# Attention scores as two fp32r products of 128 rows with a key's high and low parts side by side

## The chip, the cores and the metric

The kernel runs on one Trainium2 chip, on all 8 cores. Every core computes the whole block for its own 128 tokens; the cores exchange nothing. The time is the device time in microseconds of the slowest core.

## The reference

One layer of a hybrid encoder over 1024 tokens (a grid of 16 x 64) of width 1024, all in float32:

```python
u = rmsnorm(x); proj = u @ w_in          # q, k, v of 8 heads x 64; query, 2 gates, values, output gate of 4 heads x 128
q, k = rmsnorm(q) * qn_w, rmsnorm(k) * kn_w                  # over the 64 columns of a head
s = where(seen, q @ k.T / 8 + bias[head, row offset, column offset], -inf)   # window of 8 rows x 16 columns
y_na = softmax(s) @ v
y_hg = rmsnorm(gated_recurrence_forward + gated_recurrence_backward) * silu(g)
h = x + concat(y_na, y_hg) @ w_out
out = h + square(relu(rmsnorm(h) @ w_up)) @ w_down
```

## The kernel before, in words

The work is a list UNITS of projection units, one after the other on TensorE: gates of the recurrence (g4, g2, g1, oM, om), its values (hv), the queries (q, turned by tq), the queries of the recurrence (hq), the output gate (hg), eight units of keys k0 to k7, ten of window values v0 to v9 with the recurrence's output (o) and its transpose (mT) between them, four of the output projection (wo), and 16 pairs of the MLP (up, dn). A unit is 8 slices of the contraction, each with three fp32r products (lines 1311 to 1313): high times high, low times high, high times low. "High" is a value rounded to fp32r by a ScalarE copy, "low" the rest, by a subtraction. Weights come as panels of 1 MB, loaded by SP (line 577), ScalarE makes the high part (line 653), VectorE the low part in the place of the raw panel (line 557). The lists HI_BEFORE, LO_BEFORE and LO_AMID say ahead of which unit, or within which, each panel is split; every engine goes through UNITS in the same order and does what its lists name at each unit.

Behind each of the k and v units stand pieces of the attention, laid out by attention_slots(): `after` lists k0 to k7, then v0 to v9, and `at` gives each piece the place of a unit in it, which the text calls a slot. For a core's 128 queries and 576 keys of the window (two halves of 288, KHALF):
- "mean": VectorE scales unit k(i) into qk_raw (line 1103), ScalarE squares it (line 806), TensorE multiplies by a matrix of 1/64 in each head's block (line 1555), ScalarE makes the inverse root (lines 668 and 669), VectorE multiplies (line 1116, into kT). Unit k(i) is two heads (a pair, 64 rows each) by one half of the keys. The two tq units do the same for the queries, into q_pairs (line 1113). QK_UNITS are these ten units, numbered j.
- "score": step s is a pair of heads and one half of the keys. TensorE makes two fp32 products of 64 rows, one for each head, into the PSUM tile wide (line 1567). VectorE puts the mask into the bias (line 1125), subtracts and takes the row's minimum into probs and half_min (line 1134), and after the second half joins the minima (line 1139). The scores have the sign turned, so that the minimum is the maximum. ScalarE issues the load of the next pair's bias (line 819), once the mask of this step is done.
- "exp": two exponentials on ScalarE with their sums (line 825), once for each pair.
- "turn": five transposes of probs on TensorE (line 1583); the results are taken by ScalarE (line 829) and, the last, by VectorE (line 1144).
- "value": products with the window values (line 1595); "sums", "inverse" and "take" divide by the sums.

Eight score steps stand in slots 5, 6, 8, 9, 10, 11, 12, 13; the exponentials in 7, 9, 11, 13; the transposes of head h in slot h + 8; the mean of unit k(i) in slot i + 1. In one slot TensorE does a level of the recurrence (line 1543) first, in slots 1 to 7, then the pieces by the order mean, value, inverse, turn, score, last mean (that of k7, in slot 8). A step waits for the one before it: score(s) for the mask of step s - 1, a mean for the roots of the mean before it and for the transposes taken by VectorE until then (pT_dve), a transpose for its exponential. GpSimd has no work in this kernel.

The functions that the change touches:

Of the kernel before, what the change touches and what calls it, by code (L numbers as in the profile page):

```python
# [219 lines left out]
def hybrid_block(nc, w_first, panels, x_own, x_oth, x_win, x_rows, x_tok, consts, lev_masks, na_mask, na_bias, out):  # L220
    ctx = ExitStack()
    with ctx:
# [46 lines left out]
        half_min = place("half_min", [P, 2, NA_HEADS])  # L269
# [49 lines left out]
        kT = over("kT", [P, PAIRS, KEYS], w)  # L319
        bias_at = w[0]  # L320
        bias = over("bias", [P, 2, 2, KHALF], w)
# [4 lines left out]
        qk_raw = [over("qk_raw0", [P, KHALF], w)]  # L326
        qk_sq = [over("qk_sq0", [P, KHALF], lower), over("qk_sq1", [P, KHALF], upper)]
        w = [v_at, v_end]
        v_win = over("v_win", [P, 5, 512], w)
        q_pairs = over("q_pairs", [P, PAIRS, P], w)  # L330
        qk_raw.append(over("qk_raw1", [P, KHALF], w))
# [127 lines left out]
        heads_done, min_ready = sem("heads_done"), sem("min_ready")  # L459
# [42 lines left out]
        def pair_ready(p):  # L502

            return QK_UNITS.index(UNIT[("k", 2 * p + 1)]) + 1
# [62 lines left out]
        def _(sp):  # L567
# [44 lines left out]
            for n in range(5, len(PANELS)):  # L612
                if n in ROWS_BEFORE:
                    load_rows(ROWS_BEFORE[n])
                if n == WINDOW_BEFORE:

                    sp.wait_ge(proj_done, UNIT[("hv", 5)] + 1)
                    load_x(B_WIN)
                    sp.wait_ge(proj_done, UNIT[("hv", 6)] + 1)
                    load_x(B_WIN + 1)  # L620
                if n == BIAS_BEFORE:
                    sp.wait_ge(part_done, 3)
                    for h in range(2):
                        sp.dma_start(bias[:, h, :, :], na_bias[:, 0:2, KHALF * h:KHALF * h + KHALF]).then_inc(bias_load[h], 16)
# [8 lines left out]
            sp.wait_ge(out_store, 16 * len(OUT_PARTS))  # L633

        @block.scalar
        def _(act):
# [153 lines left out]
            def queries_in(u):  # L790

                i = UNITS[u][1]
                act.wait_ge(proj_done, u + 1)
                act.wait_ge(part_done, 3)
                act.activation(qk_sq[i][:, 0:256], unit_bank(u)[:, 0:256], ACT.Square).then_inc(qk_sq_done, 1)
                act.activation(qk_raw[i][:, 0:256], unit_bank(u)[:, 0:256], ACT.Copy).then_inc(act_freed, 1)
# [6 lines left out]
            def qk_square(u):  # L803
                i = QK_UNITS.index(u)
                act.wait_ge(*freed(u))
                act.activation(qk_sq[i % 2][:, :], qk_raw[i % 2][:, :], ACT.Square).then_inc(qk_sq_done, 1)

            def qk_root(u):
                i = QK_UNITS.index(u)
                n = 256 if UNITS[u][0] == "tq" else KHALF  # L810
                act.wait_ge(qk_mean_done, i + 1)
                inverse_root(qk_sq[i % 2][:, 0:n], bank[5][:, 0:n], qk_rs_done)

            def next_bias(s):

                p, half = divmod(s, 2)
                if p + 1 < PAIRS:
                    act.wait_ge(masked, s + 1)
                    act.dma_start(bias[:, half, :, :], na_bias[:, 2 * p + 2:2 * p + 4, KHALF * half:KHALF * half + KHALF]
                                  ).then_inc(bias_load[half], 16)  # L820
# [57 lines left out]
            for u, (kind, i) in enumerate(UNITS):  # L878
# [4 lines left out]
                if (kind, i) == ("wo", 0):  # L883
                    heads_hi(1)
                if u in GATE_UNITS:
# [68 lines left out]
                for what, h in ATTENTION_AFTER.get(u, ()):  # L954
                    if what == "mean":
                        qk_root(UNIT[("k", h)])
                    elif what == "score":
                        next_bias(h)
                    elif what == "exp":
                        score_exp(2 * h)  # L960
                        score_exp(2 * h + 1)
                    elif what == "turn":
                        take_pT(h)
                    elif what == "inverse":
                        inverse_in()
                    elif what == "take":
                        heads_hi(h)

        @block.vector
        def _(dve):  # L970
# [126 lines left out]
            def qk_input(u):  # L1097
                kind, i = UNITS[u]
                j = QK_UNITS.index(u)
                dve.wait_ge(proj_done, u + 1)  # L1100
                dve.wait_ge(qk_done, j - 1)
                dve.wait_ge(rs_done, 3)
                dve.tensor_tensor(qk_raw[j % 2][:, :], unit_bank(u)[:, 0:KHALF],
                                  rs_win[:, KHALF * (i % 2):KHALF * (i % 2) + KHALF], ALU.mult).then_inc(dve_freed, 1)

            def qk_result(u):
                kind, i = UNITS[u]
                j = QK_UNITS.index(u)
                dve.wait_ge(qk_rs_done, j + 1)
                if kind == "tq":  # L1110
                    dve.wait_ge(part_done, 3)
                    src, r = (t[j % 2][:, 0:256].rearrange("p (h t) -> p h t", h=2) for t in (qk_raw, qk_sq))
                    ins = dve.scalar_tensor_tensor(q_pairs[:, 2 * i:2 * i + 2, :], src, qw, r, ALU.mult, ALU.mult)
                else:
                    p, half = divmod(i, 2)
                    ins = dve.scalar_tensor_tensor(kT[:, p, KHALF * half:KHALF * half + KHALF], qk_raw[j % 2][:, :],  # L1116
                                                   cst[:, C_QK + 1:C_QK + 2], qk_sq[j % 2][:, :], ALU.mult, ALU.mult)
                ins.then_inc(qk_done, 1)

            def mask_bias(s):  # L1120

                p, half = divmod(s, 2)
                dve.wait_ge(bias_load[half], 16 * (p + 1))
                hidden = key_mask[:, KHALF * half:KHALF * half + KHALF].unsqueeze(1).to_broadcast([P, 2, KHALF])
                step(dve.scalar_tensor_tensor(bias[:, half, :, :], hidden, BIG, bias[:, half, :, :], ALU.mult, ALU.subtract))  # L1125

            def mask_scores(s):
                p, half = divmod(s, 2)
                dve.wait_ge(score_done, s + 1)
                if p >= 2 and half == 0:  # L1130
                    dve.wait_ge(pT_done, 2 * p - 2)
                for x in range(2):
                    h = 2 * p + x
                    ins = dve.tensor_tensor_reduce(probs[:, h % 4, KHALF * half:KHALF * half + KHALF], wide[:, x, 0:KHALF],  # L1134
                                                   bias[:, half, x, :], 1.0, 3e38, ALU.add, ALU.min, half_min[:, half, h:h + 1])
                ins.then_inc(masked, 1)
                if half:
                    dve.wait_ge(masked, s + 1)
                    dve.tensor_tensor(s_min[:, 2 * p:2 * p + 2], half_min[:, 0, 2 * p:2 * p + 2], half_min[:, 1, 2 * p:2 * p + 2],
                                      ALU.min).then_inc(min_ready, 1)  # L1140
# [167 lines left out]
        def _(pe):  # L1308
# [237 lines left out]
            def qk_mean(u, after):  # L1546
# [8 lines left out]
                pe.matmul(bank[5][:, 0:n], head_mean, qk_sq[j % 2][:, 0:n], start=True, stop=True).then_inc(qk_mean_done, 1)  # L1555

            def score(s):

                p, half = divmod(s, 2)
                pe.wait_ge(qk_done, pair_ready(p))  # L1560
                if s:
                    pe.wait_ge(masked, s)
                else:
                    pe.wait_ge(rs_done, 3)
                for x in range(2):
                    rows = slice(64 * x, 64 * x + 64)
                    ins = pe.matmul(wide[:, x, 0:KHALF], q_pairs[rows, p, :], kT[rows, p, KHALF * half:KHALF * half + KHALF],  # L1567
                                    start=True, stop=True)
                ins.then_inc(score_done, 1)

            def turn_probs(h, after):
# [9 lines left out]
                for t, (a, n) in enumerate(KEY_TILES):  # L1581
                    dst = bank[4][:, P * t:P * t + P] if t < 4 else bank[5][0:n, 320:448]
                    ins = pe.transpose(dst, probs[:, h % 4, a:a + n], ident)  # L1583
# [92 lines left out]
def attention_slots():  # L1676
# [4 lines left out]
    at |= {("exp", p): (7, 9, 11, 13)[p] for p in range(PAIRS)}  # L1681
# [3 lines left out]
    order = ("mean", "value", "inverse", "turn", "score", "last mean", "exp", "sums", "take")  # L1685
# [122 lines left out]
```

## Time and profile before

| | us |
|---|---|
| median of 2 runs | 357.09 (356.75 to 357.43) |
| the profiled execution, its own time | 357.27 |
| its span, slowest core | 355.5 (cores 353.2 to 355.5) |
| mean granted TensorE clock, share of full speed | 0.91 on every core |
| busy: TensorE products / VectorE / ScalarE / GpSimd | 349.0 / 250.7 / 232.6 / 0.2 |

The span is what the profiler recorded between the first and the last instruction of the slowest core; 1.8 us of the execution's own time lie around it. Busy times of TensorE overlap, since products are pipelined: a product's duration is longer than the distance to the next start, and it is the distances that add up.

### The profile page before, as it was taken

The page shows a single profiled execution, that of the slowest core. Times are in us where ns is not written, and L with a number is a line of the kernel's source. Part 1 is how long each engine was busy: PE and PEld are TensorE (multiplying, and loading weights), DVE is VectorE, ACT ScalarE, POOL GpSimd, SP SyncE. Part 2 cuts the span into 40 slices and gives each one's busy share as a digit, 9 for nine tenths or more (in the row PEclk, how much of TensorE's full clock was granted, in tenths as well). Part 3 has the DMA queues.
Part 4 walks back from the last instruction along what each step waited for, and adds up shares of the span by engine and source line. Part 5 has one row for each costly group of instructions (what it writes and reads, how often), then busy time and mean ns, then how long its engine had stood idle before and what let it go on. Part 6 is the DMA issues. An engine that isn't in the chain of part 4 may idle for free. (4 is left out here: it accounts for less than half of the span.)

```text
span 355.5 us, 5998 instructions; the slowest of 8 cores (353.2 to 355.5 us)
## 1 busy us (share of the span) xinstructions
PE 349.0 (98%) x2406; PEld 321.7 (90%) x2406; DVE 250.7 (71%) x342; ACT 232.6 (65%) x354; POOL 0.2 (0%) x4
## 2 busy tenths in 40 slices
PE   8999999999999999999999999999999999999996
PEld 3788899999999999999999888899999989898984
DVE  0779875945945348558789867514878999788883
ACT  2986499859885794556622746455689876767660
POOL 0000000000000000000000000000000000000000
PEclk9988888888888888888899999999999999999999
DMA  6999633185525551970321424609999999999911
GB/s 123 293 359 331 223 147 136 43 245 212 171 112 184 201 195 51 271 262 7 128 105 33 161 66 125 232 2 325 318 350 341 339 341 346 344 343 339 334 69 59
DMA packets 14667, 73.48 MB, mean 207 GB/s; under 512 B 1648, under 2 KB 4208, under 8 KB 7344
## 3 DMA queue, kind: packets, MB, share of 16 engines
q1 hardware_dynamic: 12864, 71.30, 59.5%
q10 hardware_dynamic: 1776, 1.80, 1.9%
q8 instruction: 19, 0.31, 0.4%
q14 instruction: 8, 0.07, 0.1%
HBM read 72.57 MB, written 0.52 MB: 206 GB/s over the span
## 5 line engine op out<-in xcount | busy, mean ns | idle before, releaser
L557 DVE TENSOR_TENSOR w_lo<-w_raw,w_hi 128x2048 fp32r<-128x2048 f32 x54 | 122.4, 2285 | 14.8 <-ACT w_hi L653 14.7
L653 ACT ACTIVATE w_hi<-w_raw 128x2048 fp32r<-128x2048 f32 x54 | 103.0, 1917 | 24.8 <-DMA w_raw<-panels 20.7
L1311 PE MATMUL bank<-w_hi,xg_hi 128*128 128x256 f32 x128 | 39.5, 309 | 0.0
L1313 PE MATMUL bank<-w_hi,xg_lo 128*128 128x256 f32 x128 | 38.9, 304 | 0.0
L1312 PE MATMUL bank<-w_lo,xg_hi 128*128 128x256 f32 x128 | 38.9, 304 | 0.0
L1311 PE MATMUL bank<-w_hi,uT 128*128 128x256 f32 x128 | 36.2, 283 | 0.0
L1313 PE MATMUL bank<-w_hi,uT 128*128 128x256 f32 x128 | 36.0, 281 | 0.0
L1312 PE MATMUL bank<-w_lo,uT 128*128 128x256 f32 x128 | 36.0, 281 | 0.0
L1312 PEld LDWEIGHTS bank<-w_lo,xg_hi 128*128 128x128 f32 x128 | 28.2, 220 | 0.0
L1311 PEld LDWEIGHTS bank<-w_hi,xg_hi 128*128 128x128 f32 x128 | 28.2, 220 | 0.0
L1313 PEld LDWEIGHTS bank<-w_hi,xg_lo 128*128 128x128 f32 x128 | 28.2, 220 | 0.0
L1311 PE MATMUL bank<-w_hi,aT 128*128 128x512 f32 x64 | 26.4, 412 | 0.0
L1313 PE MATMUL bank<-w_hi,aT 128*128 128x512 f32 x64 | 25.2, 394 | 0.0
L1311 PE MATMUL bank<-w_hi,xo_hi 128*128 128x256 f32 x80 | 25.2, 315 | 0.0
L1312 PE MATMUL bank<-w_lo,aT 128*128 128x512 f32 x64 | 25.0, 391 | 0.0
L1312 PEld LDWEIGHTS bank<-w_lo,uT 128*128 128x128 f32 x128 | 24.1, 188 | 0.6
L1311 PEld LDWEIGHTS bank<-w_hi,uT 128*128 128x128 f32 x128 | 24.0, 188 | 0.5
L1312 PE MATMUL bank<-w_lo,xo_hi 128*128 128x256 f32 x80 | 24.3, 304 | 0.0
L1313 PE MATMUL bank<-w_hi,xo_lo 128*128 128x256 f32 x80 | 24.3, 304 | 0.0
L1313 PEld LDWEIGHTS bank<-w_hi,uT 128*128 128x128 f32 x128 | 24.1, 188 | 0.0
L1311 PE MATMUL bank<-w_hi,xw_hi 128*128 128x256 f32 (+1 forms) x80 | 23.5, 294 | 0.0
L1312 PE MATMUL bank<-w_lo,xw_hi 128*128 128x256 f32 (+1 forms) x80 | 22.5, 281 | 0.0
(226 smaller groups left out, 837.8 us busy)
## 6 DMA issues: line engine op xcount, KB each, us to landing
w_raw<-panels SPq DMA_DIRECT2D x54, 1024.0 KB, 14.4
rows_in<-x_rows SPq DMA_DIRECT2D x7, 512.0 KB, 9.6
xw_raw<-x_win SPq DMA_DIRECT2D x2, 1152.0 KB, 6.4
bias<-na_bias ACTq DMA_DIRECT2D x6, 288.0 KB, 3.4
xg_raw<-x_oth SPq DMA_DIRECT2D x3, 512.0 KB, 13.4
wM_raw<-w_first SPq DMA_DIRECT2D x4, 256.0 KB, 8.7
xg_raw<-x_oth SPq DMA_DIRECT2D x4, 256.0 KB, 8.1
wM_raw<-w_first SPq DMA_DIRECT2D x2, 512.0 KB, 12.4
```

The source lines that it names most:

```text
L557: dve.tensor_tensor(w_lo[SLOT[n]][:, :], w_raw[SLOT[n]][:, :], w_hi[HI_SLOT[n]][:, :].bitcast(F32), ALU.subtract).then_inc(done, 1)
L653: act.activation(w_hi[HI_SLOT[n]][:, :], w_raw[SLOT[n]][:, :], ACT.Copy).then_inc(w_hi_done, 1)
L1311: pe.matmul(dst, a[0], b[0], start=first, stop=False)
L1312: pe.matmul(dst, a[0], b[1], start=False, stop=False)
L1313: return pe.matmul(dst, a[1], b[0], start=False, stop=last)
```

## The change

The scores are computed for one head and all 576 keys in a step, by four fp32r products of all 128 rows. k_heads holds for each head a key's high part in the 64 rows where its values lie and its low part in the other 64; q_both holds the query's high part in both halves of the rows, q_low its low part in the own rows and zeros in the others. q_both times k_heads is high times high plus high times low, q_low times k_heads is low times high. ScalarE makes the high parts (two copies of 64 rows for each of the ten units), GpSimd the low parts (two subtractions), and a DMA from GpSimd's queue brings the low part of a key, or the high part of a query, to the other 64 rows. The minimum, the exponential and the load of the bias go by head, the exponential follows its score in the same slot, and probs has two buffers instead of four.

```diff
+        q_both = over("q_both", [P, NA_HEADS, P], w, F32R)
+        k_low = over("k_low", [P, 2, KHALF], w, F32R)
+        qk_value = over("qk_value", [P, 2, KHALF], w)
-        probs = over("probs", [P, 4, KEYS], w)
+        probs = over("probs", [P, 2, KEYS], w)
+        q_low = over("q_low", [P, NA_HEADS, P], w, F32R)
+        k_heads = over("k_heads", [P, NA_HEADS, 5 * P], [pT_at, pT_end], F32R)
...
+        MEANS_IN = {QK_UNITS.index(w): u for u, w in MEAN_AFTER.items()}
+        MEANS_IN |= {QK_UNITS.index(UNIT[("k", i)]): u for u in ATTENTION_AFTER for what, i in ATTENTION_AFTER[u] if what == "mean"}
+        QK_HI_BEFORE = {u + 1: j for j, u in MEANS_IN.items()}
+        def own_heads(j):
+            i = UNITS[QK_UNITS[j]][1]
+            for par, rows, others in BOTH_ROWS:
+                yield par, slice(4 * i + par, 4 * i + par + 3, 2), rows, others
...
+        @block.gpsimd
+        def _(pool):
+            pool.wait_ge(part_done, 3)
+            pool.memset(q_low[:, :, :].bitcast(F32), 0.0).then_inc(q_low_zero, 1)
+            for j, u in enumerate(QK_UNITS):
+                kind, i = UNITS[u]
+                pool.wait_ge(qk_hi_done, 2 * j + 2)
+                if kind == "tq":
...
+                    for par, heads, rows, others in own_heads(j):
+                        value = qk_value[rows, j % 2, 0:256].rearrange("p (h t) -> p h t", h=2)
+                        pool.tensor_tensor(q_low[rows, heads, :], value, q_both[rows, heads, :].bitcast(F32),
+                                           ALU.subtract).then_inc(qk_lo_done, 1)
+                    for par, heads, rows, others in own_heads(j):
+                        pool.dma_start(q_both[others, heads, :], q_both[rows, heads, :]).then_inc(qk_moved[j % 2], 16)
+                else:
...
+                    pool.wait_ge(qk_moved[j % 2], 32 * (j // 2))
+                    for par, rows, others in BOTH_ROWS:
+                        pool.tensor_tensor(k_low[rows, j % 2, :], qk_value[rows, j % 2, :], k_heads[rows, 2 * p + par, cols].bitcast(F32),
+                                           ALU.subtract).then_inc(qk_lo_done, 1)
+                    pool.wait_ge(qk_lo_done, 2 * j + 2)
+                    for par, rows, others in BOTH_ROWS:
+                        pool.dma_start(k_heads[others, 2 * p + par, cols], k_low[rows, j % 2, :]).then_inc(qk_moved[j % 2], 16)
...
+            def qk_hi(j):
+                kind, i = UNITS[QK_UNITS[j]]
+                act.wait_ge(qk_done, j + 1)
...
+                    for par, rows, others in BOTH_ROWS:
+                        act.activation(k_heads[rows, 2 * p + par, KHALF * half:KHALF * half + KHALF], qk_value[rows, j % 2, :],
+                                       ACT.Copy).then_inc(qk_hi_done, 1)
             def score_exp(h):
-                act.wait_ge(min_ready, h // 2 + 1)
-                t = probs[:, h % 4, :]
+                act.wait_ge(masked, h + 1)
+                t = probs[:, h % 2, :]
                 act.activation(t, t, ACT.Exp, scale=-1.0, bias=s_min[:, h:h + 1], accum_out=s_sum[:, h:h + 1]).then_inc(exp_done, 1)
+                if h + 2 < NA_HEADS:
+                    act.dma_start(bias[:, h % 2, :], na_bias[:, h + 2, :]).then_inc(bias_load[h % 2], 16)
...
                     panel_hi(m)
                 if (kind, i) == ("wo", 0):
                     heads_hi(1)
+                if u in QK_HI_BEFORE:
+                    qk_hi(QK_HI_BEFORE[u])
...
             def qk_result(u):
                 dve.wait_ge(qk_rs_done, j + 1)
+                if j >= 2:
+                    dve.wait_ge(qk_lo_done, 2 * j - 2)
+                dve.scalar_tensor_tensor(qk_value[:, j % 2, 0:n], qk_raw[:, j % 2, 0:n], weight, qk_sq[:, j % 2, 0:n],
+                                         ALU.mult, ALU.mult).then_inc(qk_done, 1)
...
+            def mask_scores(h):
+                dve.wait_ge(score_done, h + 1)
+                if h >= 2:
+                    dve.wait_ge(pT_done, h - 1)
+                dve.tensor_tensor_reduce(probs[:, h % 2, :].rearrange("p (j c) -> p j c", j=2), wide[:, :, 0:KHALF],
+                                         bias[:, h % 2, :].rearrange("p (j c) -> p j c", j=2),
+                                         1.0, 3e38, ALU.add, ALU.min, s_min[:, h:h + 1]).then_inc(masked, 1)
...
+            def score(h):
+                for i in range(2):
+                    pe.wait_ge(qk_moved[i], 32 * (h // 2 + 2))
+                pe.wait_ge(qk_lo_done, 2 * (2 * (h // 2) + 4))
+                if h:
+                    pe.wait_ge(masked, h)
...
+                for term, q in enumerate((q_both, q_low)):
+                    for half in range(2):
+                        ins = pe.matmul(wide[:, half, 0:KHALF], q[:, h, :], k_heads[:, h, KHALF * half:KHALF * half + KHALF],
+                                        start=term == 0, stop=term == 1)
...
-    at |= {("exp", p): (7, 9, 11, 13)[p] for p in range(PAIRS)}
```

## Rows read from the trace of the kernel before

**Rows 1.** The page, busy time of each engine (us, share, instructions).

```profile
PE 349.0 (98%) x2406; PEld 321.7 (90%) x2406; DVE 250.7 (71%) x342; ACT 232.6 (65%) x354; POOL 0.2 (0%) x4
```

**Rows 2.** Stretches: PE, PEld, DVE, ACT, POOL busy; clock, DMA share, GB/s.

```profile
182.00:188.00 6.00, 6.00 (x44) 5.23 (x43) 5.83 (x10) 1.72 (x4) 0.00 (x0) 1.00 0.01 3
...
194.00:200.00 6.00, 6.00 (x50) 5.89 (x49) 5.90 (x12) 3.02 (x8) 0.00 (x0) 1.00 0.30 108
200.00:206.00 6.00, 5.75 (x43) 4.44 (x41) 3.71 (x11) 4.44 (x7) 0.00 (x0) 1.00 0.52 168
206.00:218.00 12.00, 12.00 (x98) 10.64 (x96) 7.30 (x20) 5.39 (x13) 0.00 (x0) 1.00 0.27 68
...
240.00:337.00 97.00, 96.50 (x697) 89.33 (x696) 81.66 (x74) 71.88 (x80) 0.00 (x0) 1.00 1.00 339
```

**Rows 3.** Order of time, TensorE, slots 4 and 5: start, duration, instruction.

```profile
180.77 0.65 PE L1555 MATMUL bank<-qk_sq,cst 128*128 128x288 f32 x2
181.04 0.51 PE L1311 MATMUL bank<-xw_hi,w_hi 128*128 128x288 f32 x1
181.39 0.29 PE L1312 MATMUL bank<-xw_lo,w_hi 128*128 128x288 f32 x1
...
185.34 0.65 PE L1555 MATMUL bank<-qk_sq,cst 128*128 128x288 f32 x2
...
186.85 0.30 PE L1312 MATMUL bank<-xw_lo,w_hi 128*128 128x288 f32 x1
186.98 0.29 PE L1313 MATMUL bank<-xw_hi,w_lo 128*128 128x288 f32 x1
```

**Rows 4.** Order of time, TensorE, slots 10, 12 and 14.

```profile
208.95 0.71 PE L1583 MATMUL bank<-cst,probs 128*128 128x128 f32 x5
...
210.50 0.28 PE L1312 MATMUL bank<-w_lo,xw_hi 128*128 128x256 f32 x1
...
217.36 0.71 PE L1583 MATMUL bank<-cst,probs 128*128 128x128 f32 x5
...
218.68 0.49 PE L1404 MATMUL bank<-own_v,scores 128*128 128x128 f32 x2
...
231.66 0.77 PE L1583 MATMUL bank<-cst,probs 128*128 128x128 f32 x5
232.18 0.36 PE L1311 MATMUL bank<-w_hi,xw_hi 128*128 128x256 f32 x1
232.38 0.28 PE L1312 MATMUL bank<-w_lo,xw_hi 128*128 128x256 f32 x1
232.50 0.28 PE L1313 MATMUL bank<-w_hi,xw_lo 128*128 128x256 f32 x1
```

**Rows 5.** Order of time, TensorE, the mean of k7 in slot 8.

```profile
201.22 0.72 PE L1555 MATMUL bank<-qk_sq,cst 128*128 128x288 f32 x2 [0.25 <-DVE pT L1144]
```

**Rows 6.** Order of time, VectorE, slots 6 to 8.

```profile
195.47 0.46 DVE L1134 CUSTOM_DVE_ANT_0 probs<-wide,bias 128x288 f32<-128x288 f32 x1
195.85 0.08 DVE L1134 DVE_READ_ACCUMULATOR2_ANT half_min<- 128x1 f32 x1
...
196.45 0.46 DVE L1103 TENSOR_TENSOR qk_raw<-bank,rs_win 128x288 f32<-128x288 f32 x1
...
200.38 0.51 DVE L1116 SCALAR_TENSOR_TENSOR kT<-qk_raw,cst,qk_sq 128x288 f32<-128x288 f32 x1
200.80 0.27 DVE L1144 COPY pT<-bank 64x128 f32<-64x128 f32 x1
```

**Rows 7.** Groups of instructions (ScalarE's squares), then the page's DMA issues.

```profile
L806 ACT ACTIVATE qk_sq<-qk_raw 128x288 f32<-128x288 f32 x8 | 3.5, 442 | 21.1 <-DVE qk_raw L1103 21.1
...
bias<-na_bias ACTq DMA_DIRECT2D x6, 288.0 KB, 3.4
```

**Rows 8.** Order of time, VectorE: the first and last result of the ten units.

```profile
153.44 0.49 DVE L1113 SCALAR_TENSOR_TENSOR q_pairs<-qk_raw,cst,qk_sq 128x256 f32<-128x256 f32 x1 [3.53 <-ACT qk_sq L669]
...
204.09 0.52 DVE L1116 SCALAR_TENSOR_TENSOR kT<-qk_raw,cst,qk_sq 128x288 f32<-128x288 f32 x1 [1.47 <-ACT qk_sq L669]
```

More of the change, by code:

```diff
@@ L811, in qk_root @@
                 act.wait_ge(qk_mean_done, i + 1)
[L812 to L820, printed above, removed]
+                inverse_root(qk_sq[:, i % 2, 0:n], bank[5][:, 0:n], qk_rs_done)
+            def qk_hi(j):
+                kind, i = UNITS[QK_UNITS[j]]
+                act.wait_ge(qk_done, j + 1)
+                if kind == "tq":
+                    for par, heads, rows, others in own_heads(j):
+                        act.activation(q_both[rows, heads, :], qk_value[rows, j % 2, 0:256].rearrange("p (h t) -> p h t", h=2),
+                                       ACT.Copy).then_inc(qk_hi_done, 1)
+                else:
+                    p, half = divmod(i, 2)
+                    for par, rows, others in BOTH_ROWS:
+                        act.activation(k_heads[rows, 2 * p + par, KHALF * half:KHALF * half + KHALF], qk_value[rows, j % 2, :],
+                                       ACT.Copy).then_inc(qk_hi_done, 1)
             def score_exp(h):
-                act.wait_ge(min_ready, h // 2 + 1)
-                t = probs[:, h % 4, :]
+                act.wait_ge(masked, h + 1)
+                t = probs[:, h % 2, :]
                 act.activation(t, t, ACT.Exp, scale=-1.0, bias=s_min[:, h:h + 1], accum_out=s_sum[:, h:h + 1]).then_inc(exp_done, 1)
+                if h + 2 < NA_HEADS:
+                    act.dma_start(bias[:, h % 2, :], na_bias[:, h + 2, :]).then_inc(bias_load[h % 2], 16)
             def take_pT(h):
@@ L957, in _ @@
                     elif what == "score":
[L958 to L961, printed above, removed]
+                        score_exp(h)
                     elif what == "turn":
@@ L1109, in qk_result @@
                 dve.wait_ge(qk_rs_done, j + 1)
[L1110 to L1140, printed above, removed]
@@ new lines, in qk_result, with mask_bias @@
+                if j >= 2:
+                    dve.wait_ge(qk_lo_done, 2 * j - 2)
+                n, weight = (256, qw[:, 0:1]) if kind == "tq" else (KHALF, cst[:, C_QK + 1:C_QK + 2])
+                dve.scalar_tensor_tensor(qk_value[:, j % 2, 0:n], qk_raw[:, j % 2, 0:n], weight, qk_sq[:, j % 2, 0:n],
+                                         ALU.mult, ALU.mult).then_inc(qk_done, 1)
+            def mask_bias(h):
+                dve.wait_ge(bias_load[h % 2], 16 * (h // 2 + 1))
+                step(dve.scalar_tensor_tensor(bias[:, h % 2, :], key_mask[:, :], BIG, bias[:, h % 2, :], ALU.mult, ALU.subtract))
@@ L1554, in qk_mean @@
                     pe.wait_ge(pT_dve, turned)
[L1555 to L1562, printed above, removed]
+                pe.matmul(bank[5][:, 0:n], head_mean, qk_sq[:, j % 2, 0:n], start=True, stop=True).then_inc(qk_mean_done, 1)
+            def score(h):
[4 more added lines that the diff above has]
+                    pe.wait_ge(masked, h)
                 else:
                     pe.wait_ge(rs_done, 3)
[L1565 to L1568, printed above, removed]
+                for term, q in enumerate((q_both, q_low)):
+                    for half in range(2):
+                        ins = pe.matmul(wide[:, half, 0:KHALF], q[:, h, :], k_heads[:, h, KHALF * half:KHALF * half + KHALF],
+                                        start=term == 0, stop=term == 1)
                 ins.then_inc(score_done, 1)
@@ L1680, in attention_slots @@
     at |= {("score", h): (5, 6, 8, 9, 10, 11, 12, 13)[h] for h in range(NA_HEADS)}
-    at |= {("exp", p): (7, 9, 11, 13)[p] for p in range(PAIRS)}
     at |= {("turn", h): h + 8 for h in range(NA_HEADS)}
     at |= {("value", 0): 13, ("value", 1): 14, ("sums", 0): 14, ("inverse", 0): 15, ("take", 0): 16}
-    order = ("mean", "value", "inverse", "turn", "score", "last mean", "exp", "sums", "take")
+    order = ("mean", "value", "inverse", "turn", "score", "last mean", "sums", "take")
     return {u: sorted((x for x in at if at[x] == j), key=lambda x: (order.index("last mean" if x == ("mean", 7) else x[0]), x[1])) for j, u in enumerate(after)}
```

35 lines of the change are left out of this document (18 added, 17 removed).

## The prediction

> **What bounds the kernel now.** I read the page's busy shares and the chain of waits first, then the stretches, then the order of time on TensorE and VectorE around the scores. TensorE is busy 98% of the span [rows 1], and the chain that ended last runs mostly through its product lines. The stretches say where that is not the whole story [rows 2]: from 182 to 200 us VectorE is busy 5.8 to 5.9 of each 6 us beside a full TensorE (the first and the last of three such rows stand), so there the two are level; from 200 to 206 TensorE has a quarter of a microsecond without a product; and from 240 to 337 the DMA engines are busy all the time beside it. The granted clock is 1.00 in all these rows, so durations from them can be added without scaling. I call "slot n" the place after the n-th k or v unit (k0 is slot 0, v0 slot 8). The eight score steps stand in slots 5, 6 and 8 to 13.
>
> What TensorE pays for a score step is read from the distance between starts, since durations overlap. In slot 5 the means start at 185.34 and the second product of the next unit at 186.85: 1.51 us [rows 3]. With no score step (slot 4) a mean is followed 0.27 us later by a first product that holds the next one back 0.35 us, where a later one takes 0.13 (186.85 to 186.98). In slot 10, from the start of the transposes to the second product is 1.55 us; in slot 14, which has no score step, the transposes take 0.52 us, and the first product 0.20 instead of 0.12 [rows 4].
>
> **TensorE's part of the change.** Removed: 16 fp32 products of 64 rows, which the trace shows as 32 records of 64x288. Added: 32 fp32r products of 128 rows by 288 columns, two halves times two terms for each head. The trace has no score in this form, but the k units' products have just this shape (128*128, 128x288), at 0.13 us from start to start, so one head costs 4 x 0.133 = 0.53 us. The longer first product that follows an fp32 instruction is now the first of the score step, and the next unit's first product is an ordinary one.
> - Slot 5 or 6: 0.27 + 0.35 + 3 x 0.133 + 0.13 = 1.15 us against 1.51: 0.36 us less each.
> - Slots 9, 10, 11, 13: 0.52 + 0.08 (0.20 less 0.12) + 0.53 + 0.12 = 1.25 us against 1.55: 0.30 us less each, 1.20 us in all. Slot 10 stands for them.
> - Slot 12: the fp32 product of the recurrence's output follows, 1.32 us after the transposes [rows 4]. New: 0.52 + 0.08 + 0.53 = 1.13, and up to 0.1 for going back to fp32. I take 0.10 us of gain.
> - Slot 8: 0.30 us again, but it lies ahead of the mean of k7, and there TensorE does not decide.
>
> **Where VectorE decides.** The mean of k7 starts at 201.22 after 0.25 us of idle, released by VectorE's copy of the first head's last transpose [rows 5]. That copy (200.80) ends a row of VectorE work without a gap since 183.7 [rows 2, 6]. So whatever TensorE gains in slots 5, 6 and 8 (1.02 us), its mean of k7 comes earlier only by what VectorE gains. In slot 5 and slot 6 the two masked minima of 288 columns become one of 576. Each costs 0.38 us from start to start with its 0.08 us read of the accumulator, so some 0.30 for the columns: 0.68 us instead of 0.77 (slot 5), and instead of 0.98 in slot 6, where the joining minimum of the halves goes as well (195.47 to 196.45) [rows 6]. VectorE gains 0.09 + 0.30 = 0.39 us by 201. In slot 6, TensorE also has to wait for the mask of head 0, since it comes 0.36 us earlier and the mask only 0.1; that wait lies inside the same 0.39. From 206 to 218 us VectorE is busy 7.3 of 12 us [rows 2], so from slot 9 on TensorE's gain counts in full.
>
> **ScalarE.** It makes the high parts: two copies per unit, each on 64 rows, 20 in all. Nearest row: a square of 128x288 takes 0.44 us, so 8.8 us over some 50 us [rows 7]. It idles 21.1 us in front of just these squares, waiting for VectorE [rows 7], and the copies stand ahead of a square, behind the VectorE result that they wait for. While they wait, the square, the roots and the window values queue behind them; the square of unit k(i) is wanted only a slot (5 us) later by the mean. I cost them at 0; with that cover gone it would be 0.9 us in each k slot. The exponentials move from two in slots 7, 9, 11, 13 to one in each score slot, so that the first transpose comes with its exponential three slots old. The bias of head h+2 is issued behind the exponential instead of ahead of it, about 1 us later; a bias lands 3.4 us after its issue [rows 7] and has two slots of 4.3 us. The mask of head h now waits for the transposes of head h-2, but these stand ahead of the score in the same slot: 0. SP's queue only gets the two first bias loads in another shape.
>
> **GpSimd.** It gets 20 subtractions of 64 rows, one clearing, and 20 DMAs of at most 74 KB, and nothing else runs on it. The trace has no such operation. Nearest row for a subtraction: VectorE's result of k7, 128x288, 0.52 us [rows 8]; nearest for an issue, what the bias DMA takes to land, 3.4 us, as the upper end [rows 7]. Score 0 in slot 5 needs k1, whose result is ready in slot 2; score 6 in slot 12 (218 us) needs k7, ready at 204.6 [rows 8]: 13 us for two copies, two subtractions and a transfer. The ten units come between 153.9 and 204.6 us, so the whole chain is hidden as long as one unit takes GpSimd less than (216 - 153.9) / 10 = 6.2 us (216, so that 2 us are left for the last landing). With 2 x 0.52 and two issues of 0.4 us it is 1.9 us. So its time is hidden. Not so sure is whether its reading of SBUF holds up VectorE. From below: 0. From above: in VectorE's full stretch (183.7 to 201) lie the six subtractions of k3, k4 and k5, and if each holds VectorE for its full length that is 6 x 0.52 = 3.1 us, all of which reaches the mean of k7. I take 0, since VectorE's 128x288 result takes 0.51 us inside that stretch, beside a full TensorE (200.38), and 0.52 outside of it (204.09) [rows 6, 8]; no row shows one engine's reads delaying another's. I keep both ends. Earlier contention would fall into the gap that VectorE has in slots 2 to 4 ahead of each raw key.
>
> The Trainium skill, "SBUF — State Buffer", section "SBUF: two separate sides", says otherwise: VectorE and GpSimd share a pair of SBUF ports as an exclusive lock, also taken when a VectorE operation with two SBUF inputs meets a GpSimd operation that reads SBUF; whichever is second is blocked for the whole instruction. The Trainium skill's "GPSIMD Engine Reference", section "Elementwise — side-by-side cycle accounting", has a two-input operation of 2048 columns at 4497 ns, from which 288 columns are, by my estimate, some 0.63 us. By these the six subtractions would hold VectorE up to 3.8 us, and the time would be 359.4 at worst.
>
> **Sum.** 0.39 + 1.20 + 0.10 = 1.69 us. Every later step hangs on TensorE's own pace: the DMA stream that is full from 240 us begins when TensorE frees panels, so it moves along. The profiled execution has a span of 355.5 us and a time of 357.27, which lies 0.18 above the median of 357.09: 357.27 - 1.69 = 355.6 us. What lies around the span (1.8 us) I leave as it is; that GpSimd issues DMAs now could add to it, and no row bounds that.
>
> **Rivals.**
> - VectorE held up by GpSimd (slower than before). Place: VectorE between 183.7 and 201 us, six subtractions. It decides from 1.69 / 6 = 0.28 us of hold each. At the full 0.52 us the price is 3.1: 357.27 - 1.69 + 3.1 = 358.7; at half of them hit, 357.1. For it: many of VectorE's operations there read two SBUF tiles. Against it: no row. By the skill's lock this is what happens.
> - The stream of weights gives the gain back. From 240 to 337 us the DMA engines are at 1.00 [rows 2]. If the stream, not TensorE, sets the end, the time stays at 357.3. Against it: TensorE has 96.5 of 97 us there, so it never waits for a panel.
> - VectorE does not hold the mean of k7. If its chain gives way, TensorE keeps all of its gain: 2 x 0.36 + 0.30 + 0.25 of idle + 1.30 = 2.6 us, 354.7.
> - The GpSimd chain is too slow. From 6.2 us a unit the scores wait; at 7 us the tenth unit is ready at 153.9 + 70 = 224 instead of 216, and the end moves by 8 us less the gain: 363.6. Only issues near 3 us each would do it.
>
> **Chances.** The forecast 0.5; GpSimd holding VectorE 0.3; the stream 0.09; all of TensorE's gain 0.06; a slow chain 0.05. Range 353.9 to 358.9: below it a little more than the fourth case, above it the second at full price. A difference under 2% (7 us) is about what can't be told from none; only the slow chain leaves that band, on the slow side, and only half of its cases: faster 0.01, same 0.95, slower 0.04.
>
> **What would show it.** Right: four products per head, 0.13 us apart on TensorE, 1.25 us from the transposes to the second product; one minimum of 576 columns at about 0.76 us; the mean of k7 near 200.8; no TensorE wait for GpSimd or its DMAs; ScalarE's wait ahead of the squares down by about 8 us. Wrong: two-input VectorE operations between 184 and 201 us longer, or with gaps ahead of them, beside subtractions; a wait of a score for a moved half; TensorE waiting for w_lo after 240; or a different distance between the span and the time.

## The result, and the profile after

The changed kernel takes 358.76 us (median of 11 runs, 358.52 to 359.40) against 357.03 before (10 runs, 356.67 to 357.72): ratio 1.0046, with an interval from 1.0034 to 1.0059. I had forecast 355.6, a gain of 1.5 us; it lost 1.7. Its profiled execution has a time of 358.71 us and a span of 356.6.

The page of the changed kernel, busy time of each engine, where [rows 1] stand for before:

```profile
span 356.6 us, 6064 instructions; the slowest of 8 cores (355.4 to 356.6 us)
PE 348.3 (98%) x2406; PEld 324.3 (91%) x2406; DVE 255.8 (72%) x322; ACT 242.1 (68%) x374; POOL 34.2 (10%) x45
```

The stretches, which answer to [rows 2] (core 3, the slowest):

```profile
core 3: us, PE busy (x) PEld busy (x) DVE busy (x) ACT busy (x) POOL busy (x), PEclk, DMA share, GB/s
182.00:188.00 6.00, 6.00 (x47) 5.89 (x47) 5.90 (x8) 1.91 (x5) 3.77 (x5) 1.00 0.14 27
188.00:194.00 6.00, 4.16 (x30) 3.50 (x29) 5.73 (x14) 1.68 (x5) 1.16 (x3) 1.00 0.20 30
194.00:200.00 6.00, 6.00 (x48) 5.89 (x48) 5.86 (x11) 3.23 (x9) 3.45 (x4) 1.00 0.41 113
200.00:206.00 6.00, 4.70 (x36) 4.22 (x35) 5.14 (x6) 5.68 (x11) 5.54 (x5) 1.00 0.69 201
...
240.00:337.00 97.00, 96.45 (x694) 89.11 (x693) 82.31 (x74) 73.07 (x81) 0.00 (x0) 1.00 1.00 334
```

VectorE is as full as before between 182 and 200 us, but TensorE now has holes: 1.84 us without a product from 188 to 194, 1.30 from 200 to 206. From 240 us on the stream stands as it did. So most of the loss is made before 206 us. The waits of TensorE in 140 to 240 us say behind whom:

```profile
PE wide L1598 <- DVE s_min L1169: 1.1, 1, 1.1
PE bank L1586 <- DVE pT L1175: 0.8, 1, 0.8
PE bank L1574 <- DVE queries L1133: 0.8, 1, 0.8
```

All three are VectorE (a fourth, 0.5 us ahead of the transposes at 201.36, has no releaser in the profile). None is GpSimd or its transfers. Next VectorE in order of time, cut to what differs from [rows 6, 8], and the w_lo beside it:

```profile
180.66 0.78 DVE L1129 COPY near_keys<-far_keys 128x256 f32<-128x256 f32 x1
181.47 0.97 DVE L1130 TENSOR_TENSOR far_keys<-near_keys,decay 128x256 f32<-128x256 f32 x1
...
184.26 2.29 DVE L567 TENSOR_TENSOR w_lo<-w_raw,w_hi 128x2048 fp32r<-128x2048 f32 x1
186.46 0.46 DVE L1147 TENSOR_TENSOR qk_raw<-bank,rs_win 128x288 f32<-128x288 f32 x1
186.83 0.44 DVE L1127 TENSOR_TENSOR decay<-decay 128x32 f32<-128x32 f32 x1
187.31 1.07 DVE L1128 TENSOR_TENSOR near_keys<-near_keys,decay 128x256 f32<-128x256 f32 x1
...
191.77 0.76 DVE L1169 CUSTOM_DVE_ANT_0 probs<-wide,bias 128x576 f32<-128x576 f32 x1
...
193.02 0.42 DVE L1128 TENSOR_TENSOR near_keys<-near_keys,decay 128x256 f32<-128x256 f32 x1
...
195.63 0.50 DVE L1157 SCALAR_TENSOR_TENSOR qk_value<-qk_raw,cst,qk_sq 128x288 f32<-128x288 f32 x1
196.06 1.36 DVE L1163 SCALAR_TENSOR_TENSOR bias<-key_mask,bias 128x576 f32<-128x576 uint8 x1
...
199.85 2.28 DVE L567 TENSOR_TENSOR w_lo<-w_raw,w_hi 128x2048 fp32r<-128x2048 f32 x1
202.05 1.07 DVE L1157 SCALAR_TENSOR_TENSOR qk_value<-qk_raw,cst,qk_sq 128x288 f32<-128x288 f32 x1
203.04 0.27 DVE L1175 COPY pT<-bank 64x128 f32<-64x128 f32 x1
```

and GpSimd in order of time, each row a pair of subtractions (the first undisturbed) or a pair of issues:

```profile
180.48 1.69 POOL L666 TENSOR_TENSOR k_low<-qk_value,k_heads 64x288 fp32r<-64x288 f32 x2
...
185.38 2.72 POOL L666 TENSOR_TENSOR k_low<-qk_value,k_heads 64x288 fp32r<-64x288 f32 x2 [1.86 <-ACT k_heads L861]
...
194.33 2.47 POOL L666 TENSOR_TENSOR k_low<-qk_value,k_heads 64x288 fp32r<-64x288 f32 x2 [4.87 <-ACT k_heads L861]
197.09 1.06 POOL L670 DMA_DIRECT2D k_heads<-k_low  x2 [0.29 <-POOL k_low L666]
200.01 3.75 POOL L666 TENSOR_TENSOR k_low<-qk_value,k_heads 64x288 fp32r<-64x288 f32 x2 [1.86 <-ACT k_heads L861]
```

Read the two side by side. The same near_keys takes 1.07 us beside a subtraction (187.31) and 0.42 with none (193.02); the bias mask 1.36 beside one, where it takes 0.75 elsewhere; qk_value 1.07 against 0.50. Operations with an input in PSUM (qk_raw 0.46 at 186.46) keep their length beside a subtraction. A copy from SBUF to SBUF, with one input, does not: 0.78 us at 180.66, where it takes 0.29 at 188.41 with no subtraction. In the other direction, the pair of subtractions takes 3.75 us where VectorE's w_lo is running when it begins. The lengthenings from 183.7 to 203 us are 0.26 + 0.65 + 0.61 + 0.57 = 2.1 us (decay, near_keys, the mask, qk_value). Two more lie just ahead, in the same row of VectorE work without a gap: the copy at 180.66, by 0.49, and far_keys at 181.47, 0.97 instead of 0.43. The six make 3.1 us.

The mean of k7, which answers to [rows 5]:

```profile
203.46 0.48 PE L1586 MATMUL bank<-qk_sq,cst 128*128 128x288 f32 x1 [0.82 <-DVE pT L1175]
```

I had it at 200.83; it is 2.63 us later than that. The sum closes on core 3 of both kernels, where it moved from 201.11 to 203.46, 2.35 us later: 3.1 of lengthenings, less 0.38 by which this row of VectorE work began earlier (its first operation, qk_raw, stands at 179.58 instead of 179.96), less the 0.39 that one wider minimum saves. TensorE's own steps are close to the forecast. Slots 5 and 10, which answer to [rows 3, 4]:

```profile
184.85 0.65 PE L1586 MATMUL bank<-qk_sq,cst 128*128 128x288 f32 x2
185.12 0.64 PE L1598 MATMUL wide<-k_heads,q_both 128*128 128x288 f32 x2
185.60 0.43 PE L1598 MATMUL wide<-k_heads,q_low 128*128 128x288 f32 x2
185.87 0.29 PE L1342 MATMUL bank<-xw_hi,w_hi 128*128 128x288 f32 x1
186.00 0.29 PE L1343 MATMUL bank<-xw_lo,w_hi 128*128 128x288 f32 x1
...
211.02 0.71 PE L1614 MATMUL bank<-cst,probs 128*128 128x128 f32 x5
211.48 0.51 PE L1598 MATMUL wide<-k_heads,q_both 128*128 128x288 f32 x2
...
212.21 0.28 PE L1343 MATMUL bank<-w_lo,xw_hi 128*128 128x256 f32 x1
```

In slot 5, 184.85 to 186.00 is 1.15 us, as worked out; in slot 10, 211.02 to 212.21 is 1.19 (forecast 1.25, before 1.55). On core 3 the transposes of slot 15 come 0.78 us later than before, so slots 9 to 13 gave 2.35 - 0.78 = 1.57 us. From there to the end of the span 0.4 us is added (355.4 to 356.6), which I can place (0.25 in the output projections, 0.17 in the MLP) but not explain, and the time lies 2.1 us above the span where it lay 1.8 above.

### The profile page after: what moved, and what is told of

Read it like the earlier page. It is cut to its first block and busy times, and to the rows that moved or that the text cites. A ratio compares the mean times of both kernels' runs of the same rounds, so it can differ in the third digit from the quotient of the medians.

```text
span 356.6 us, 6064 instructions; the slowest of 8 cores (355.4 to 356.6 us)
## 1 busy us (share of the span) xinstructions
PE 348.3 (98%) x2406; PEld 324.3 (91%) x2406; DVE 255.8 (72%) x322; ACT 242.1 (68%) x374; POOL 34.2 (10%) x45
```

## The experiments

**1. No reading of keys on GpSimd.** The sixteen key subtractions become a clearing of the same tile, so the keys' low parts are left out.

```diff
-pool.tensor_tensor(k_low[rows, j % 2, :], qk_value[rows, j % 2, :], k_heads[...], ALU.subtract).then_inc(...)
+pool.memset(k_low[rows, j % 2, :].bitcast(F32), 0.0).then_inc(...)
```

> The kernel after the change, but each of the 16 subtractions that GpSimd makes on keys is a clearing of the same 64x288 tile, which reads nothing from SBUF (the low parts of the keys are left out). Theory 1: VectorE is held up while GpSimd reads SBUF, so the hold of some 2.7 us goes: no VectorE operation between 177 and 204 us is longer than in the kernel before, the mean of k7 starts near 200.8 us, and the time is 356.1 us (358.8 - 2.7). Rival A: VectorE is held up by anything that GpSimd does, its writes and its descriptors among them: 357.5 to 358.8. Rival B: the ScalarE copies or the new order of the exponentials delay VectorE: 358.8, with gaps in front of VectorE's operations and not longer ones.

355.86 us beside 356.87 for before, ratio 0.9972 (0.9962 to 0.9983). All else of the change is in it: copies, transfers, semaphores, new products, and the four subtractions of the queries. Its TensorE row:

```profile
200.65 0.48 PE L1585 MATMUL bank<-qk_sq,cst 128*128 128x288 f32 x1 [0.26 <-DVE pT L1174]
```

The mean of k7 is 0.2 us from where I had forecast it. The time is 1.0 us under before, of the 1.5 that I had forecast (0.3 of the rest lies around the span, which is 2.1 us here too). So the reading subtractions cost 2.9 us by the two times, 2.6 by the two ratios, and that turns a gain into a loss. One VectorE operation was still held: near_keys<-far_keys, the copy with one input, took 0.52 us instead of 0.29 beside a clearing, while near_keys ahead of it, with two inputs, stayed at 0.43.

**2. Each key subtraction twice.**

> The kernel after the change, but each subtraction on keys is made twice, one behind the other. Theory 1: each takes some 0.83 us and holds a VectorE operation with two SBUF inputs by about 0.5 us, so eight more in the stretch from 183 to 204 us cost 2 to 4 us more: 361 to 363 us. Rival B (ScalarE's copies or the order of the exponentials): 358.8 to 359.2, since GpSimd's chain has time to spare.

386.27 us, ratio 1.0846 (1.0823 to 1.0870), far above every theory. The stretches:

```profile
182.00:188.00 6.00, 6.00 (x47) 5.89 (x47) 5.86 (x8) 1.75 (x5) 5.49 (x6) 1.00 0.14 27
188.00:218.00 30.00, 25.06 (x194) 23.64 (x193) 25.14 (x41) 17.38 (x37) 27.11 (x30) 1.00 0.40 104
218.00:230.00 12.00, 4.32 (x37) 4.08 (x35) 3.31 (x7) 4.45 (x7) 4.06 (x5) 0.79 0.43 139
260.00:340.00 80.00, 79.99 (x522) 74.57 (x521) 62.37 (x57) 55.45 (x64) 0.00 (x0) 0.81 0.99 336
```

GpSimd is busy 27.1 of 30 us: this is my slow-chain rival, met by doubling one operation, and made worse by a slow transfer. The score of slot 12 waited 7.7 us for k7's low parts. Not all of this is GpSimd's own time: their transfers were issued from 221.44 us on and landed 7.5 us after their issue, where those issued at 214.12 took 2.0; SP issued the load of a weight panel of 1 MB at 221.56. After that gap TensorE's granted clock, 1.00 from 182 us until then, is 0.79, and still 0.81 from 260 to 340 us. It isn't a mixture of the two levels, 2.4 and 1.2 GHz: from 270 to 276 us products stand evenly 0.13 to 0.14 us apart (0.12 at 1.00, 0.21 at 0.50 in run 6), and so they do up to about 176 us in the kernel before, where the granted clock is 0.81 too. The span is 30.6 us longer than before. TensorE's idle time from 188 to 230 us is some 12 us of it (12.6 against 0.3), and most of the rest comes after the gap, at this clock. That the gap brought it back is argued from the order of the two, not shown. As a measure of the hold the run says only that its direction is right: the mean of k7 came at 206.06, 2.6 us later than in the changed kernel.

**3. The twenty transfers issued by ScalarE,** one unit later, the subtractions as they are.

> The kernel after the change with the same subtractions on GpSimd, but the 20 transfers are issued from ScalarE's queue, one unit later. Theory 1: the hold comes from the subtractions, so the span stays within 0.3 us of 356.6; and what lies around the span (2.1 us in place of 1.8) belongs to the use of GpSimd's DMA queue and falls back to 1.8: 358.4 us. Rival A (descriptors written by GpSimd hold VectorE): the span falls by 1 us or more, 357.4 us or less.

359.95 us, ratio 1.0086 (1.0072 to 1.0101). near_keys still took 1.07 us, qk_value 1.03, the mask 1.15, and the mean of k7 came at 203.73: issuing transfers isn't what holds VectorE. The added loss goes with ScalarE's own queue in order of time:

```profile
204.08 1.12 ACTq L856 DMA_DIRECT2D k_heads<-k_low  x2
...
208.32 1.12 ACTq L856 DMA_DIRECT2D k_heads<-k_low  x2
```

Two issues cost it 1.1 us a unit, and TensorE then waited 1.6 and 1.5 us at the transposes. The time lay 1.8 us above the span here, as before the change.

**4. One GpSimd transfer in the kernel before.**

> The kernel before the change with one clearing and one transfer of 32 KB on GpSimd's queue at about 136 us, with nothing waiting for it. If the use of GpSimd's DMA queue costs a fixed 0.3 us around the span: span as before (355.5), time 357.4. If the 0.3 us came from the number of transfers or from what runs at the end: 357.0.

356.51 us, ratio 0.9991 (0.9983 to 1.0000), 1.73 to 1.79 us above the span. So the 0.3 us around the span is no fixed price of using this queue. It is there with twenty transfers in run 1 and the changed kernel and missing in runs 2 and 7 (1.8 us), which have them too; its cause stays open.

**5. One subtraction of 128 rows instead of two of 64.** ScalarE copies the high parts a third time, into k_low, and GpSimd subtracts in place.

```diff
+act.activation(k_low[:, j % 2, :], qk_value[:, j % 2, :], ACT.Copy).then_inc(...)
+pool.tensor_tensor(k_low[:, j % 2, :], qk_value[:, j % 2, :], k_low[:, j % 2, :].bitcast(F32), ALU.subtract).then_inc(...)
```

> The kernel after the change, but the low part of a key unit is made by one subtraction of 128 rows instead of two of 64: ScalarE writes the high part a third time, for all 128 rows, into the tile of the low part, and GpSimd subtracts in place. The same values, half the number of GpSimd operations, one ScalarE copy of 0.45 us more for each of the eight units. Theory 1 (VectorE is held for the length of GpSimd's reading, 0.83 us an operation whatever its rows): the hold is halved, 1.2 to 1.5 us come back: 357.4 us. Rival C (the hold goes by the amount read, which stays the same): 358.8. Rival D (ScalarE's third copy delays the squares): 359.2.

357.51 us, ratio 1.0016 (1.0005 to 1.0026): 1.2 us of the 1.7 are back, 1.1 by the ratios. One subtraction of 128 rows takes 0.79 to 0.85 us undisturbed, as long as one of 64, so GpSimd reads for half the time and the same data. The hold goes with GpSimd's time, not with the data.

**6. The same, with the subtractions timed** to fall beside other VectorE work by waits on GpSimd.

> As the run with one subtraction of 128 rows, but GpSimd starts it when VectorE has just begun an operation with at most one float tile from SBUF: behind the mask of the bias (so beside the 0.76 us minimum over PSUM and the next raw keys) for k3 to k7, and behind the queries of the level (beside the predicated copy) for k0 to k2. Theory 1: no VectorE operation is lengthened, the whole 2.7 us come back, 356.0 to 356.4 us, the mean of k7 near 200.9. If any VectorE operation is held, also one with a PSUM input: as the run before this one, 357.4. If the later low parts make a score wait: more than 358.

360.90 us, ratio 1.0117 (1.0102 to 1.0132), a miss. What theory 1 said of the operations came out: from 165 us on no VectorE operation beside a subtraction was lengthened (the minimum 0.76 us, qk_raw 0.45), and the mean of k7 came earlier (201.83). But the third copy stood at the head of ScalarE's queue, waiting 4.7 us in all for a tile that the delayed transfers still read. TensorE's waits:

```profile
PE bank L1618 <- ACT qk_sq L707: 2.5, 1, 2.5
PE wide L1602 <- DVE s_min L1173: 1.1, 1, 1.1
```

**7. The low parts of the keys on VectorE,** eight subtractions of 128 rows.

> The low parts of the keys made by VectorE, one subtraction of 128 rows for each of the eight units, and GpSimd only issues the transfers (and makes the low parts of the queries, early). By its own work VectorE gets 0.45 us more in each unit, three of them in its full stretch and one within slot 8: 1.35 to 1.8 us instead of the hold of 2.7, so 357.4 to 357.9 us. If VectorE were held by what GpSimd still does, 358.5 or more.

364.58 us, ratio 1.0216 (1.0200 to 1.0231), also a miss: not the 0.5 us of the operation counts, but its wait for ScalarE's copies (4.4 us in all) at the head of VectorE's full queue. TensorE waited 2.9 us for pT ahead of the mean of k7 (207.95 us) and 1.7 for the transposes before it. In runs 6 and 7 the gaps of 2.5 and 2.9 us (in run 7 with the 1.7 ahead of it) were followed by some 3 to 4 us in which products stood 0.21 us apart and more instead of 0.12. The granted clock was 0.50, the lower level of 1.2 GHz, from 208 to 210 us in run 6 and from 206 to 212 in run 7, and 1.00 again by 214.

**8. Copies of the high parts ahead of the exponential** in slots 5 and 6, on the form of run 5.

```diff
 elif what == "score":
+    if kind == "k":
+        qk_hi(QK_HI_BEFORE[u + 1])
     score_exp(h)
```

> The one-subtraction form (one GpSimd subtraction of 128 rows per k unit), with one move on ScalarE: in slots 5 and 6 the copies of the high parts stand ahead of the exponential instead of behind it. In the one-subtraction run they ended at 193.33 and 199.04 us, and the subtraction then fell on queries L1134 (1.33 us instead of 0.68) and on w_lo. Theory 1 (VectorE is held only where two SBUF inputs meet GpSimd): the copies now end about 191.2 and 197.1, the subtraction (0.8 us) falls on the masked minimum and qk_raw, which read PSUM and are not held, so VectorE keeps the 0.65 us of each collision: mean k7 about 1.0 us earlier than in the one-subtraction run, time near 356.5 (ratio 0.9985 to before, at least 0.9975). Rival (any VectorE operation is held, only by chance not seen): minimum and qk_raw lengthened to 1.2 us or so, time unchanged at 357.5 (ratio 1.0015).

On this chip most cores had a granted clock of 1.00 from the start. On most cores until then the mean was 0.91 (0.81 up to about 176 us and 1.00 after). With every core at 1.00, before took 338 us, not 357. There the ratio is 1.0099 (1.0079 to 1.0118), by it some 3.3 us more, so as a time the expectation missed. What it said of the operations came out. VectorE and GpSimd in slot 5:

```profile
175.41 0.76 DVE L1172 CUSTOM_DVE_ANT_0 probs<-wide,bias 128x576 f32<-128x576 f32 x1
...
176.09 0.45 DVE L1150 TENSOR_TENSOR qk_raw<-bank,rs_win 128x288 f32<-128x288 f32 x1
...
177.91 0.69 DVE L1136 TENSOR_TENSOR queries<-queries,decay 128x512 f32<-128x512 f32 x1
```

```profile
175.65 0.79 POOL L665 TENSOR_TENSOR k_low<-qk_value,k_low 128x288 fp32r<-128x288 f32 x1 [2.68 <-issue]
```

The subtraction lies under the minimum and qk_raw, which read PSUM, and nobody is held; in run 5 the queries beside it took 1.33 us, here 0.69.

**9 and 10. Idle GpSimd work in the kernel before:** four subtractions of 64x128 after each k result, nothing waiting for them; and the same with copies.

```diff
+pool.wait_ge(qk_done, j + 1)
...
+pool.tensor_tensor(spare[0:64, :], cst[0:64, 0:P], cst[0:64, 2 * P:3 * P], ALU.subtract).then_inc(...)  # run 9
+pool.tensor_copy(spare[0:64, :], cst[0:64, 0:P]).then_inc(...)  # run 10, in its place
```

> The kernel before, plus four idle GpSimd subtractions of 64x128 (two SBUF inputs, constants, a spare tile) after each of the eight k results, one behind the other; nothing waits for them, no DMA. No row has this size; from 0.83 us for 64x288 I expect about 0.4 us each, 1.6 us per unit. Theory 1 (the operations themselves hold VectorE, not the data chain of the change): VectorE's two-SBUF-input operations in 183 to 201 us lengthened by up to 0.4 us each, two or three per unit, mean k7 of the kernel before later by 1.5 to 3 us, time 358.5 to 360 (ratio 1.004 to 1.008). Rival (the change's order on VectorE and ScalarE was the cause, not GpSimd): no lengthening, time as before within 0.3 us.

> As the run with four idle subtractions per k unit, but each is a copy of 64x128 with one SBUF input. Theory 1a (what holds VectorE is that GpSimd reads SBUF at all while VectorE has two SBUF inputs): the same VectorE operations lengthened, by the shorter length of a copy, time within 0.8 us of the run with subtractions. Theory 1b (only GpSimd operations with two inputs hold VectorE): no lengthening, time as before within 0.3 us (ratio 0.999 to 1.001).

Run 9: ratio 1.0081 (1.0061 to 1.0100), run 10: 1.0013 (1.0000 to 1.0027), both beside the 338 us. VectorE in run 9, and in run 10:

```profile
169.32 0.64 DVE L1095 TENSOR_TENSOR near_keys<-near_keys,decay 128x256 f32<-128x256 f32 x1
169.99 0.43 DVE L1096 COPY near_keys<-far_keys 128x256 f32<-128x256 f32 x1
170.45 0.63 DVE L1097 TENSOR_TENSOR far_keys<-near_keys,decay 128x256 f32<-128x256 f32 x1
```

```profile
168.22 0.55 DVE L1095 TENSOR_TENSOR near_keys<-near_keys,decay 128x256 f32<-128x256 f32 x1
168.80 0.29 DVE L1096 COPY near_keys<-far_keys 128x256 f32<-128x256 f32 x1
169.13 0.42 DVE L1097 TENSOR_TENSOR far_keys<-near_keys,decay 128x256 f32<-128x256 f32 x1
```

So GpSimd alone, with nothing else of the change, lengthens VectorE's operations, the copy with one input (0.43 instead of 0.29) among them. A reader with one input does it too (near_keys 0.55 instead of 0.42), but not each time: at 158.49 and 162.32 near_keys stood at 0.43 beside the same copies. The kernel hardly moves: theory 1a holds for the mechanism in part, and its time was set too high.

**11 and 12. Early copies and the changed kernel as a pair.**

> The kernel of the early-copies run again, beside the changed kernel on one chip, since that run met TensorE at its full clock from the start (spans of 336.5 to 339.0 us), where the others had 0.91 on the mean. Theory 1 (the price is the time for which VectorE is held where it sets the pace; early copies take it away in slots 5 and 6): it beats the changed kernel by 1 to 2.5 us whatever the clock; against the kernel before it is at most 0.3 us slower where the mean clock is 0.91, and 2 to 3.5 us slower where the clock is full from the start, since VectorE then sets the pace from about 140 us on and the subtractions of the q units and of k0 to k3 count too. Rival (the +3.3 us of that run is a cost of the early copies themselves): it is slower than the changed kernel in either case.

> The changed kernel itself, as the other half of the pair. Where the mean clock is 0.91: 358.7 us, 1.7 above before, as first measured. Where the clock is full from the start, by theory 1: 4 to 6 us slower than before (two subtractions of 64 rows per unit hold longer than the one of 128, which cost about 4 us on the cores that ran at full clock), so ratio 1.012 to 1.018. Rival (the price does not depend on who sets the pace): the same 1.7 us, ratio 1.005.

With every core at a clock near 1.00, before took 339.64 us, the early copies 342.13, ratio 1.0070 (1.0047 to 1.0092), and the changed kernel 344.52, ratio 1.0141 (1.0115 to 1.0166). Spans of single cores of the three kernels in these runs, sorted by their clock (medians):

| mean granted clock | before | early copies | changed |
|---|---|---|---|
| 0.91 | 354.7 | 354.4 | 356.35 |
| 1.00 | 336.1 | 338.65 | 341.2 |

The early copies, with the one subtraction of run 5, win 2 to 2.5 us over the changed kernel at either clock. Against before they are level at 0.91 (6 and 14 core spans, too few for 0.3 us) and lose 2.5 us at full clock. There the change costs 5.1 us instead of 1.65. The changed kernel at that clock, VectorE beside the low parts of q and of k0:

```profile
147.84 1.19 DVE L1127 TENSOR_TENSOR decay<-forget 128x512 f32<-128x512 f32 x1
149.06 1.08 DVE L1128 TENSOR_TENSOR near_keys<-near_keys,forget 128x256 f32<-128x256 f32 x1
...
156.13 1.03 DVE L1127 TENSOR_TENSOR decay<-decay 128x256 f32<-128x256 f32 x1
```

The operations were held as long in the first profile of the changed kernel (decay 1.19 us at 162.28, near_keys 1.06 at 163.50), where TensorE, at a clock of 0.81, did not wait for them. At full clock its steps are shorter and VectorE's are not, and it waited twice for VectorE's queries, 2.8 us in all against 0.8, and 1.8 us for a root of ScalarE (at 146.40) against none. So more of the holds reach TensorE; how the 5.1 us divide among them was not tested.

No version was found that is shown to beat both kernels in time and keeps the low parts of the keys.

## Why the prediction was wrong

The step that failed is in the part on GpSimd: "Whether its reading of SBUF holds up VectorE ... I take 0". It does: six VectorE operations take 3.1 us longer up to the mean of k7, and without the subtractions of keys the kernel is 2.6 to 2.9 us faster (run 1). The row that I leaned on, VectorE's result at 0.51 us beside a full TensorE [rows 6, 8], says nothing of GpSimd, which did no work in that profile; with no row on either side, 0 was not the nearest value but one end of the range. The first rival, at its full price 358.7, is what happened. I had also taken VectorE's row without a gap to begin at 183.7; it begins at 180.08 in the profile before, and 1.0 of the 3.1 us falls between, beside the subtractions of k2.

By the Trainium skill, "SBUF — State Buffer", section "SBUF: two separate sides", the pair of ports is locked for a whole instruction when a VectorE operation with two SBUF inputs meets a GpSimd operation that reads SBUF. Here the trace agrees: two-input operations lengthened (0.42 to 1.07 us), those with a PSUM input not (0.46), GpSimd held in its turn (3.75 instead of 1.69 us for a pair), and a GpSimd copy with one input enough in some places (0.55 against 0.42), though not in all (0.43 at 158.49). VectorE's own copy with one SBUF input was held as well (0.78 against 0.29), so two inputs are not the only case.

- VectorE decides when the mean of k7 comes: right, and the reason why the holds reached the end. TensorE's wait for pT ahead of it is 0.82 us, where it was 0.25.
- TensorE's score step: 1.15 us in slot 5, as forecast. For slots 9 to 13 I gave 1.30 us, and 1.57 were found: 0.05 more a slot.
- One wider minimum: 0.76 us with its read beginning 0.68 after it, as forecast; with the subtractions gone (run 1) the mean of k7 came within 0.2 us of where the 0.39 put it.
- ScalarE's copies at no cost: its wait ahead of the squares fell from 21.1 [rows 7] to 6.3 us, more than the 8 forecast, since it now waits at the copies (6.0 us) instead. In run 1 TensorE waited for none of them. But they, and their place behind the exponential, decide when GpSimd starts, and so whom it meets (run 8).
- A subtraction, taken at 0.52 us by VectorE's row, is 0.84 undisturbed and 1.12 on the mean. By the Trainium skill, "GPSIMD Engine Reference", section "Elementwise — side-by-side cycle accounting", my estimate was 0.63; the measurement decides. The chain of a unit, 1.9 us by my sum, was 1.69 + 0.3 + 1.06 = 3.05 and up to 5.1, still under the 6.2 from which it would have decided; run 2 went past that.
- Around the span: left as it was, it grew by 0.3 us.
- That the rival's price met the time is in part luck. It priced six subtractions at 0.52 us, 3.1 in all, between 183.7 and 201. Found were six held operations with 3.1 us, two of them outside that stretch, 0.4 us by which VectorE's row began earlier, 0.3 more gain in slots 9 to 13, and 0.4 + 0.3 us later on that no step had.

## What to carry to other kernels

Work given to an idle GpSimd isn't free where VectorE sets the pace: price it at its full length in each VectorE operation with two SBUF inputs, and each copy from SBUF to SBUF, that it can meet, or place it under operations that read PSUM. Ask who sets the pace at full TensorE clock too; the same change cost three times as much there (5.1 against 1.65 us). A moved operation that has to wait is worst at the head of a full queue (runs 3, 6, 7), more than its own duration.

## What the runs showed of the hardware that I had not expected

- The hold goes both ways, and the one that began first keeps its length: VectorE's w_lo of 2.28 us, begun at 199.85, isn't lengthened and GpSimd's pair, begun at 200.01, takes 3.75 us; where a subtraction of the queries was running (154.48 to 156.89 us) w_lo, at 156.32, took 2.71.
- A clearing by GpSimd, which reads nothing, held VectorE's copy with one input (0.52 instead of 0.29 us, run 1) and not the operation with two (0.43).
- A SBUF-to-SBUF transfer issued by ScalarE costs its queue 0.47 to 0.62 us, a bias load 0.33; on GpSimd an issue takes 0.53.
- A TensorE gap of 7.7 us was followed by a granted clock of 0.8 for the rest of the run (some 156 us), the level that both kernels have up to about 176 us; gaps of 2.5 and 2.9 us went with a clock of 0.50 for 2 to 6 us. Beside the gaps of up to 1.1 us in the changed kernel it stayed at 1.00.
